# Weight stream of a hybrid encoder layer: at most two units under way from the down projection on

## The chip, the cores and the metric

The kernel runs on the 8 cores of one Trainium2 chip. Every core runs the same program on its own 32 of the 256 positions, and no core speaks with another. The metric is the device time of the slowest core, in microseconds (us).

## What is computed

One layer over 256 positions of width 2048, in float32: a projection, a convolution group and a state-space group side by side, an output projection, and a gated feed-forward part. Cut to what matters here:

```python
h = rmsnorm(x, norm_mix_pre[l])
proj = h @ w_in[l]                       # GLU a, gate, z, xBC, dt
...                                      # convolution group u, state-space group y
mix = jnp.concatenate([u, y], axis=-1) @ w_out[l]
x = x + rmsnorm(mix, norm_mix_post[l])
h = rmsnorm(x, norm_ffn_pre[l])
f = (jax.nn.silu(h @ w_gate[l]) * (h @ w_up[l])) @ w_down[l]
x = x + rmsnorm(f, norm_ffn_post[l])
```

The feed-forward width is 5632. All weights together are some 200 MB, and every core reads all of them once.

## The kernel before, in words

**The weights as one stream.** The host lays every weight matrix out as *units* of [128 partitions x up to 4096 numbers], each contiguous in HBM; a full unit is 2 MB. SBUF holds a ring of 8 slots (`ring`, `SLOTS`). A list `stream` names all units in the order in which they are used: 20 units of the input projection (`MIX_ORDER`), 8 of the output projection (from `AT_OUT`), 48 of the gate and up projections in three passes over the feed-forward columns (`AT_FFN`; 32 full ones, then 16 of 1.5 MB), and the down projection from `AT_DOWN` on: 20 full units, three of 1 MB (`w_last`) and two of 0.5 MB (`w_end`), one for each half of the output columns.

**Who issues.** SyncE issues the loads of x and of the dt weights, then loops over `stream` (lines 283 to 286). From the ninth unit on it waits until TensorE has finished the unit that held the slot before (`multiplied`), and issues one DMA for the unit. After the loop it waits for the first half of the result and stores it (line 288); ScalarE stores the other half (line 484).

**How a landing is counted.** Each slot has a semaphore `unit_loaded[slot]`. A DMA is spread over 16 DMA engines, each of which adds one when its share has landed, so a unit n has landed on all of them when the semaphore of its slot stands at 16 x (n // 8) + 16. TensorE waits for that before it multiplies (`unit`). The DMA engines take their shares of the queued units in turn and do not wait for each other.

**What uses it.** TensorE multiplies unit by unit: `column_blocks` (line 766), `glu_unit` (744), `c_unit`, `z_unit`, then `row_product` (884) for the output projection, the gate/up loop (942), and `row_product` again for the down projection, with the core's 32 rows as the stationary operand in four column tiles of 32. Behind the last unit, ScalarE squares the sums (447), TensorE joins them over the tiles (893), ScalarE takes the root (453), VectorE the inverse (655) and the last scaling and addition (694), and the two stores follow. The order of the work is written out by hand; nothing plans it.

Of the kernel before, what the change touches and what calls it, by code (L numbers as in the profile page):

```python
# [53 lines left out]

UNIT = 4096
SLOTS = 8
GLU_K = UNIT // (2 * DC)
GLU_UNITS = KC // GLU_K
C_K = UNIT // (GROUPS * P)
# [35 lines left out]
def build(nc, x_win, x_own, params, post, w_dt, w_glu, w_c, w_blocks, w_z, w_out, w_ffn, w_down, w_last, w_end, out):  # L95
    ctx = ExitStack()
    with ctx:
# [12 lines left out]
        def keep(name, shape):  # L110
            return sb(name, shape)[0]

        def sem(name):
            return ctx.enter_context(nc.semaphore(name))

        ring = keep("ring", [P, SLOTS, UNIT])

# [72 lines left out]

        unit_loaded = [sem(f"unit_loaded{i}") for i in range(SLOTS)]
        multiplied = sem("multiplied")
# [49 lines left out]
        for w, (_, width), k in zip(w_ffn, PASSES, PASS_K):  # L242
            AT_FFN.append(len(stream))
            stream += [(w[n], k * 2 * TILES * width) for n in range(KC // k)]
        AT_DOWN = len(stream)
# [32 lines left out]
        @block.sync  # L278
        def _(sp):
            for h in range(WH):  # L280
                sp.dma_start(x_rows[:, h, :], x_win[h * P:(h + 1) * P, :]).then_inc(x_loaded[h], 16)
            sp.dma_start(dt_cols[:, :, :], w_dt).then_inc(dtw_loaded, 16)
            for n, (src, size) in enumerate(stream):
                if n >= SLOTS:
                    sp.wait_ge(multiplied, n - SLOTS + 1)
                sp.dma_start(ring[:, n % SLOTS, 0:size], src).then_inc(unit_loaded[n % SLOTS], 16)
            sp.wait_ge(out_made, 1)
            sp.dma_start(out[:, 0:RW // 2], h_row[:, 0:RW // 2]).then_inc(stored, 16)
            sp.wait_ge(stored, 16 * 2)
# [45 lines left out]
        def _(act):  # L335
# [107 lines left out]
            def row_squares(n, part, rows):  # L443

                sums, _, _ = row_stat(n)
                width = rows.shape[1]
                act.activation(sq_work[:, part * width:(part + 1) * width], rows, ACT.Square,  # L447
                               accum_out=sums[:, part:part + 1]).then_inc(sums_squared, 1)

            def row_root(n):  # L450
                _, rms, _ = row_stat(n)
                act.wait_ge(sums_joined, n + 1)
                act.activation(rms, ps[:, STAT_BANKS[n], n:n + 1], ACT.Sqrt, bias=eps, scale=1.0 / D).then_inc(rms_made, 1)
# [243 lines left out]
        def _(pe):  # L697
            def unit(n):

                pe.wait_ge(unit_loaded[n % SLOTS], 16 * (n // SLOTS) + 16)  # L700
                return ring[:, n % SLOTS, :]
# [34 lines left out]
            def glu_unit(n):  # L736

                w = unit(AT["glu", n]).rearrange("p (k g b j c) -> p k g b j c", k=GLU_K, g=2, b=NB, j=NT)
                for i in range(GLU_K):
                    k = GLU_K * n + i  # L740
                    for g in range(2):
# [305 lines left out]
```

## Time and profile before

| what | value |
|---|---|
| median of 2 runs | 605.55 us (603.72 to 607.39) |
| profiled execution, its own time | 605.32 us |
| its span on the slowest core (core 7) | 603.6 us |
| spans of the 8 cores | 599.7 to 603.6 us |
| data moved by the DMA queues of that core | 200.49 MB, mean 332 GB/s |
| TensorE matmul busy | 382.9 us, 63% |
| VectorE, ScalarE, GpSimd busy | 63.5, 54.2, 5.5 us |
| chain that ended last: DMA, TensorE, ScalarE | 72%, 26%, 1% |

The span runs from the first to the last instruction of a core; the execution's time has some 1.7 us around it. The *chain that ended last* is followed back from the last instruction: at each step to what released it. A *landing* is the moment at which a DMA's last engine has counted up. In a *window*, the DMA share is the mean busy share of the core's 16 DMA engines, and GB/s what they moved; a packet is booked where it starts, so in windows of a fraction of a microsecond both are coarse.

### The profile page before, as it was taken

The numbers are of one execution on the slowest core, as the hardware profiler recorded it, in microseconds if no ns is written. First come the engines' busy times: TensorE is split into PE (matmuls) and PEld (weight loads), VectorE is DVE, ScalarE is ACT, GpSimd is POOL, SyncE is SP. The second block draws the span as 40 slices with busy tenths as digits, with TensorE's granted clock in tenths as the row PEclk, the third lists the DMA queues.
The fourth block names the chain that finished last, engine by engine and source line by source line (L and its number), as shares of the span: only waits on it lengthen the run. The fifth ranks groups of instructions, "written<-read, shape, count | busy, mean of one in ns | idle before, by whom it ended". The sixth has DMA issues, their size and how long they took to land.

```text
span 603.6 us, 5545 instructions; the slowest of 8 cores (599.7 to 603.6 us)
## 1 busy us (share of the span) xinstructions
PE 382.9 (63%) x2541; PEld 171.0 (28%) x2541; DVE 63.5 (11%) x117; ACT 54.2 (9%) x107; POOL 5.5 (1%) x26
## 2 busy tenths in 40 slices
PE   2899999999964635445464554644545644645655
PEld 2758657587610101000010100111101212212222
DVE  1241011475301000000000000000000000000001
ACT  4242111311410100000000000000000100000000
POOL 3000000000000000000000000000000000000000
PEclk9999999999996776776867756677775766556577
DMA  8999999999999999999999999999999999999981
GB/s 266 334 343 338 343 340 343 341 342 343 339 343 343 341 342 346 346 341 345 342 341 346 344 344 341 338 339 346 346 342 349 338 345 339 342 339 347 344 310 43
DMA packets 15583, 200.49 MB, mean 332 GB/s; under 512 B 1732, under 2 KB 2244, under 8 KB 2632
## 3 DMA queue, kind: packets, MB, share of 16 engines
q1 hardware_dynamic: 15120, 199.50, 96.6%
q10 hardware_dynamic: 440, 0.64, 0.3%
q8 instruction: 20, 0.33, 0.2%
q14 instruction: 3, 0.02, 0.0%
HBM read 199.87 MB, written 0.26 MB: 332 GB/s over the span
## 4 chain that ended last, share of the span: by engine, by line
DMA 72%; PE 26%; ACT 1%; DVE 0%; issue 0%; DVEq 0%; SPq 0%
DMA ring<-in_w_ffn 42%; DMA ring<-in_w_down 15%; PE ps L766 12%; DMA ring<-in_w_out 7%; DMA ring<-in_w_last 6%; PE ps L744 5%; PE ps L942 3%; PE ps L884 2%; DMA x_rows<-in_x_win 2%; PE ps L821 1%; PE ps L754 1%; ACT x_t L356 0%; ACT xs_t L345 0%; PE ps L721 0%; PE ps L840 0%; PE ps L812 0%
## 5 line engine op out<-in xcount | busy, mean ns | idle before, releaser
L942 PE MATMUL ps<-ring,h_t 128*32 128x512 f32 (+1 forms) x768 | 136.6, 853 | 128.3 <-DMA ring<-in_w_ffn 127.5
L884 PE MATMUL ps<-ring,hid_t 128*32 128x256 f32 x704 | 74.3, 595 | 58.6 <-DMA ring<-in_w_down 56.8
L942 PEld LDWEIGHTS ps<-ring,h_t 128*32 128x32 f32 x768 | 25.9, 141 | 236.1 <-DMA ring<-in_w_ffn 186.3
L766 PE MATMUL ps<-x_t,ring 128*128 128x256 f32 x384 | 84.8, 380 | 0.0
L766 PEld LDWEIGHTS ps<-x_t,ring 128*128 128x128 f32 x384 | 72.4, 190 | 12.0 <-issue 2.1
L884 PEld LDWEIGHTS ps<-ring,hid_t 128*32 128x32 f32 x704 | 30.9, 158 | 101.8 <-DMA ring<-in_w_down 53.8
L681 DVE TENSOR_TENSOR hidden<-ps,silu_gate 128x512 f32<-128x512 f32 (+1 forms) x3 | 1.9, 647 | 264.2 <-PE ps L942 264.2
L744 PE MATMUL ps<-ring,x_t 128*64 128x512 f32 x128 | 28.3, 595 | 0.0
L475 ACT ACTIVATE silu_gate<-ps 128x512 f32<-128x512 f32 (+1 forms) x3 | 1.7, 561 | 239.4 <-PE ps L942 239.4
L884 PE MATMUL ps<-ring,y_t 128*32 128x512 f32 x64 | 11.8, 877 | 10.9 <-DMA ring<-in_w_out 10.9
L572 DVE SCALAR_TENSOR_TENSOR xs_t<-x_pad,par,xs_t 128x256 f32<-128x256 f32 x24 | 11.6, 484 | 47.7 <-ACT x_pad L378 47.1
L688 DVE TENSOR_TENSOR scaled<-ps,post_g 128x256 f32<-128x256 f32 x2 | 0.8, 424 | 132.9 <-ACT sq_work L447 132.9
L447 ACT ACTIVATE sq_work<-ps 128x256 f32<-128x256 f32 (+1 forms) x3 | 1.4, 454 | 147.2 <-PE ps L884 147.2
L744 PEld LDWEIGHTS ps<-ring,x_t 128*64 128x64 f32 x128 | 8.8, 137 | 17.7 <-issue 17.7
L712 PE MATMUL ps<-ident,x_rows 128*128 128x128 f32 x32 | 5.5, 347 | 12.4 <-DVE x_rows L493 12.4
L545 DVE TENSOR_TENSOR taps_prod<-u_near,par 128x992 f32<-128x992 f32 x8 | 9.5, 1190 | 3.5 <-ACT u_near L406 3.3
L549 DVE TENSOR_REDUCE u<-taps_prod 128x32 f32<-128x992 f32 x8 | 9.5, 1186 | 0.3
L376 ACT ACTIVATE xs_t<-ps,par 128x256 f32<-128x256 f32 x8 | 4.5, 564 | 46.7 <-PE ps L766 46.7
L712 PEld LDWEIGHTS ps<-ident,x_rows 128*128 128x128 f32 x32 | 5.0, 184 | 12.7 <-issue 11.6
L884 PEld LDWEIGHTS ps<-ring,y_t 128*32 128x32 f32 x64 | 2.2, 138 | 19.5 <-DMA ring<-in_w_out 13.7
L821 PE MATMUL ps<-ring,x_t 128*32 128x256 f32 x128 | 7.5, 381 | 0.0
L884 PE MATMUL ps<-ring,u 128*32 128x512 f32 x64 | 7.5, 595 | 0.0
(149 smaller groups left out, 143.2 us busy)
## 6 DMA issues: line engine op xcount, KB each, us to landing
ring<-in_w_ffn SPq DMA_DIRECT2D x32, 2048.0 KB, 46.3
ring<-in_w_down SPq DMA_DIRECT2D x20, 2048.0 KB, 46.2
ring<-in_w_ffn SPq DMA_DIRECT2D x16, 1536.0 KB, 35.6
ring<-in_w_glu SPq DMA_DIRECT2D x8, 2048.0 KB, 37.1
ring<-in_w_out SPq DMA_DIRECT2D x8, 2048.0 KB, 33.1
ring<-in_w_blocks SPq DMA_DIRECT2D x6, 2048.0 KB, 32.7
ring<-in_w_z SPq DMA_DIRECT2D x4, 2048.0 KB, 28.3
ring<-in_w_c SPq DMA_DIRECT2D x2, 2048.0 KB, 33.1
```

The source lines that it names most:

```text
L376: act.activation(dst, src, ACT.Identity, bias=pcol("xb", i), scale=pcol("xw", i * TAPS4 + TAPS4 - 1)).then_inc(x_first, 1)
L545: dve.tensor_tensor(taps_prod[:, :, :], windows(u_near[:, b, at:at + 1], [1, OWN], [1, TAPS]), pcol("dw_w", b * TAPS, TAPS).unsqueeze(1).t ...
L549: dve.tensor_reduce(u[:, b, :], taps_prod[:, :, :], AXIS_X, ALU.add).then_inc(conv_done, 1)
L572: dve.scalar_tensor_tensor(dst, x_pad[:, m % 2, k:k + WIN], pcol("xw", i * TAPS4 + k), dst, ALU.mult, ALU.add).then_inc(x_tap, 1)
L681: dve.tensor_tensor(hidden[:, i % 2, 0:width], ps[:, pass_banks(i)[1], 0:width], silu_gate[:, i % 2, 0:width], ALU.mult).then_inc(hid_made, 1)
L712: last = pe.transpose(ps[:, q, i * P:(i + 1) * P], x_rows[:, h, (k0 + i) * P:(k0 + i + 1) * P], ident[:, :])
L744: last = pe.matmul(near_tile(NB * g + b, j), x_t[:, k, WIN - NEAR:WIN], w[:, i, g, b, j, :], start=(k == 0), stop=(k == KC - 1))
L754: last = pe.matmul(near_tile(C_BANK, j)[:, 0:CW], x_t[:, k, WIN - NEAR:WIN], w[:, i, j, :], start=(k == 0), stop=(k == KC - 1))
L766: last = pe.matmul(ps[:, block_bank(m), 0:WIN], w[:, b, k, :], x_t[:, k, :], start=(k == 0), stop=(k == KC - 1))
L821: last = pe.matmul(tile(Z_BANK, j)[:, 0:GPT * GW], x_t[:, k, WIN - OWN:WIN], w[:, i, j * GPT * GW:(j + 1) * GPT * GW], start=(k == 0), sto ...
L884: last = pe.matmul(tile(bank, j)[:, 0:width], chunk, w[:, i, j, b, :], start=(first and i == 0), stop=(final and i == len(chunks) - 1))
L942: last = pe.matmul(tile(pass_banks(i)[g], j)[:, 0:width], h_t[:, k, :], w[:, q, g, j, :], start=(k == 0), stop=(k == KC - 1))
```

## The change

A constant `FLIGHT = 2` is added. In SyncE's loop, every unit n from `AT_DOWN` on (25 of them) first waits until unit n - 2 has landed on all 16 DMA engines; then come the old wait for the slot and the issue, both as before. Nothing else changes: the same units, sizes, order and slots.

```diff
 UNIT = 4096
 SLOTS = 8
+FLIGHT = 2
...
             for n, (src, size) in enumerate(stream):
+                if n >= AT_DOWN:
+                    landed = n - FLIGHT
+                    sp.wait_ge(unit_loaded[landed % SLOTS], 16 * (landed // SLOTS) + 16)
                 if n >= SLOTS:
                     sp.wait_ge(multiplied, n - SLOTS + 1)
                 sp.dma_start(ring[:, n % SLOTS, 0:size], src).then_inc(unit_loaded[n % SLOTS], 16)
```

## Rows read from the trace of the kernel before

**Rows 1.** The page's slices: GB/s in each of 40 slices.

```profile
GB/s 266 334 343 338 343 340 343 341 342 343 339 343 343 341 342 346 346 341 345 342 341 346 344 344 341 338 339 346 346 342 349 338 345 339 342 339 347 344 310 43
```

**Rows 2.** Windows of core 7: stretch, length, engines' busy us, PEclk, DMA share, GB/s.

```profile
30.00:210.00 180.00, 159.75 (x996) 99.72 (x994) 53.19 (x98) 37.59 (x73) 0.00 (x0) 0.94 1.00 342
...
465.00:580.00 115.00, 62.58 (x583) 25.17 (x579) 0.56 (x1) 1.98 (x3) 0.00 (x0) 0.61 1.00 342
```

**Rows 3.** Chain of waits of core 7, its end: start us, us, what.

```profile
460.86 44.92 DMA ring<-in_w_down
...
560.33 34.69 DMA ring<-in_w_last
595.01 0.14 issue
595.15 3.64 PE ps L884 x32
```

**Rows 4.** Timeline of TensorE, core 7: start us, us, line, operation, count, idle before.

```profile
458.01 2.79 PE L942 MATMUL ps<-ring,h_t 128*32 128x384 f32 x16 [1.52 <-DMA ring<-in_w_ffn]
462.54 2.79 PE L942 MATMUL ps<-ring,h_t 128*32 128x384 f32 x16 [1.74 <-DMA ring<-in_w_ffn]
468.95 3.60 PE L884 MATMUL ps<-ring,hid_t 128*32 128x256 f32 x32 [3.62 <-DMA ring<-in_w_down]
...
587.79 4.48 PE L884 MATMUL ps<-ring,hid_t 128*32 128x256 f32 x48 [2.38 <-DMA ring<-in_w_down]
```

**Rows 5.** Issues of line 286: timeline, the last one with its landing, the page's part 6.

```profile
432.05 109.44 SPq L286 DMA_DIRECT2D ring<-in_w_down  x20
...
L286 SPq DMA_DIRECT2D ring<-in_w_end x1: 327/327/327, 572.7 to 572.7; - x1
...
DMA to landing us min/median/max: 24.8/24.8/24.8
...
ring<-in_w_down SPq DMA_DIRECT2D x20, 2048.0 KB, 46.2
```

**Rows 6.** Windows of core 7 at the end; the two last columns are DMA share and GB/s.

```profile
588.00:590.00 2.00, 2.00 (x28) 1.39 (x24) 0.00 (x0) 0.00 (x0) 0.00 (x0) 0.61 0.28 115
592.00:594.00 2.00, 1.34 (x24) 0.50 (x16) 0.00 (x0) 0.00 (x0) 0.00 (x0) 1.00 0.06 25
584.00:597.50 13.50, 9.32 (x104) 4.71 (x96) 0.00 (x0) 0.00 (x0) 0.00 (x0) 0.75 0.30 110
```

**Rows 7.** First load: timeline, window, landing (line 281); then the store's landing (line 288).

```profile
0.81 0.85 SPq L281 DMA_DIRECT2D x_rows<-in_x_win  x2
...
1.40:1.60 0.20, 0.00 (x0) 0.00 (x0) 0.00 (x0) 0.00 (x0) 0.20 (x3) 1.00 0.00 0
1.60:1.80 0.20, 0.00 (x0) 0.00 (x0) 0.00 (x0) 0.00 (x0) 0.20 (x1) 1.00 0.34 41
...
DMA to landing us min/median/max: 6.8/8.8/10.8
...
DMA to landing us min/median/max: 1.8/1.8/1.8
```

**Rows 8.** Windows of core 0 (two rows), core 1, core 6, core 7 (two rows).

```profile
586.00:590.00 4.00, 3.40 (x33) 1.82 (x37) 0.00 (x0) 0.00 (x0) 0.00 (x0) 0.50 0.90 341
584.00:598.00 14.00, 8.94 (x102) 4.27 (x99) 0.70 (x2) 0.95 (x4) 0.00 (x0) 0.71 0.51 190
...
584.00:598.00 14.00, 7.91 (x97) 3.96 (x97) 0.45 (x2) 0.95 (x4) 0.00 (x0) 0.88 0.38 143
...
584.00:598.00 14.00, 9.56 (x100) 4.36 (x100) 0.85 (x2) 1.13 (x5) 0.00 (x0) 0.73 0.44 163
...
586.00:590.00 4.00, 2.21 (x28) 1.57 (x32) 0.00 (x0) 0.00 (x0) 0.00 (x0) 0.80 0.44 164
584.00:598.00 14.00, 9.82 (x108) 4.95 (x104) 0.00 (x0) 0.07 (x1) 0.00 (x0) 0.74 0.29 106
```

**Rows 9.** Chain of waits of core 0 behind its last landing.

```profile
596.52 0.67 PE ps L884 x8
```

## The prediction, made before the changed kernel ran

> **What bounds the kernel now.** I read the page's slices first. The data rate stands between 334 and 349 GB/s from the second slice to the last but two; only the last two fall off (310, then 43) [rows 1]. The windows add the share of DMA time: 1.00 at 342 GB/s both from 30 to 210 us and from 465 to 580 [rows 2]. So the 16 DMA engines never lack work; at the 343 GB/s of most slices each moves 343/16 = 21.4 GB/s; a unit of 2 MB (131,072 bytes on each engine) takes 131,072/21.4 = 6.1 us. The chain of waits then says what ends last: in its end, from 460.86 us on, it is long DMA pieces (44.92 and 34.69 us are shown) with one unit's matmuls between them, and after the last landing only matmuls, the norm and the store [rows 3]. TensorE waits for each unit: in the down projection it needs 3.60 us of work per unit of 6.1 [rows 4]. The weight stream is the bound.
>
> Now the end. The last whole unit of the down projection is taken up at 587.79, so it landed at 587.7 [rows 4]. The last piece (half a megabyte) is issued at 572.7 and lands 24.8 us later, at 597.5 [rows 5]. Between these two landings lie three pieces of 1 MB and two of 0.5 MB, 4 MB in all, 262,144 bytes on each engine. At 21.4 GB/s that is 12.25 us; it took 9.8. The windows show why: the DMA share is down to 0.28 from 588 to 590 us and stands at 0.06, which is one engine of 16, from 592 [rows 6]. The engines do not finish together. One engine is far behind, and because the others have nothing left it now runs at 262,144/9.8 = 26.7 GB/s. From 584 to 597.5 the mean share is 0.30 [rows 6], so the mean engine was done 0.70 x 13.5 = 9.5 us before the last one. This lag is what the change touches.
>
> **The change part by part.** It adds one wait on SyncE ahead of each of the 25 issues from the down projection on, and moves those issues later. A wait costs the engine nothing that matters: nothing is queued behind it on SyncE but the same stream and the first half of the store, and the store needs the last unit anyway. Three effects are left.
>
> (a) *The switch.* Now the first down unit is issued at 432.05 [rows 5]. With the wait it goes out when the last unit but one of the third gate/up pass has landed, at 458.0, and that pass's last unit lands at 462.5 [rows 4]. I call R the time from a landing to the first data of the unit that it releases. Ends for R: from below, the first load of the kernel is issued at 0.81 and no packet starts before the window 1.60 to 1.80 [rows 7], 0.9 us; with 0.14 us from a landing to the engine's reaction [rows 3], R = 1.0. From above, that first 1 MB load has landed 6.8 us after its issue [rows 7], of which 1.05 MB at 343 GB/s is 3.1, so R = 3.7 + 0.14 = 3.9, with all loads of the start in its way. The 128 KB store at the end takes 1.8 us from issue to landing [rows 7], R = 2.0 with the 0.14. I take 2.0, as most nearly one issue by itself, and keep 1.0 and 3.9. The new data then start at 460.0, on all engines.
>
> How far are engines apart at 458? If the lag has grown evenly, it is 458/590 = 0.78 of its final size: the mean engine of core 7 finishes its gate/up work 0.78 x 9.5 = 7.4 us before 462.5, at 455.1, the fastest (0.78 x 13.5) at 452. From 452 to 460 the mean engine is idle 4.9 of 8 us, busy share 0.4; on core 6, whose last engine lags less (share 0.44 over 14 us, [rows 8]), it is about 0.7. What does the slow engine gain from idle neighbours? In the eight cores' windows 586 to 590 the mean share is 0.70 and the mean rate 263 GB/s, that is 263/(0.70 x 16) = 23.5 GB/s per busy engine (the first and last of the eight are in [rows 8]); alone it is 26.7. At a share between 0.4 and 0.7 I take 24.5: the slow engine gains 8 x (24.5/21.4 - 1) = 1.2 us. Bounds: 0, and 8 x (26.7/21.4 - 1) = 2.0. So the slow engine ends the pass at 461.3 and all the others, restarted together at 460.0, lead it by 1.3 us instead of 7 to 10.
>
> (b) *The 19 further whole units.* A unit is issued when the one two before it has landed, and the slowest engine then still has a whole unit of 6.1 us to move. It does not run dry while R is under 6.1; a faster engine does not while its lead is under 6.1 - 2.0 = 4.1 us. The lead of 1.3 grows by 9.5 x 128/590 = 2.1, to about 3.4. So nobody idles, the rate stays 343 GB/s, and the slow engine's pace is as before. The last whole unit lands at 587.7 - 1.2 = 586.5. This also shows the point of the whole sum: the end is set by the slow engine's bytes over its rate, and that rate rises only while others are idle. The change moves their idle time from the end to the switch; it does not add to it.
>
> (c) *The tail.* The slow engine again has 262,144 bytes to move, now with the others only some 3 us ahead. In pieces of 1 MB (about 3 us) the lead that needs no waiting is 3 - 2 = 1 us, so the others idle part of the time; I take the rate measured at share 0.70, 23.5 GB/s: 2.8 us per 1 MB piece. They land at 2.8, 5.6 and 8.4 us after the last whole unit, the first half megabyte at 9.8. The second is issued at 8.4, its data start at 10.4, 0.6 us after the engine ran dry, and it lands at 11.8. Today the last landing comes at 9.8. Then 586.5 + 11.8 = 598.3, plus 0.14 and the 0.67 us of 8 matmuls that core 0 shows behind its last landing [rows 9]: 599.1. Core 7 now ends its matmuls at 598.81, as its pieces come in a bunch (32 matmuls in 3.64 us, [rows 3]).
>
> Sum: -1.2 (switch) + 2.0 (tail) - 0.5 (no bunch) = +0.3 us. The profiled execution took 605.3, its span 603.6 and 1.7 around it; with +0.3 it is 605.6. The median of the runs is 605.55, 0.2 above, so the forecast is **605.9 us**, no change that can be told. Ends: switch 2.0 and a tail as short as today's 9.8 give 596.3 instead of 598.8, 603.1 us; switch 0 and R = 3.9 in the tail give the pieces at 2.6, 6.5, 9.1, 11.7 and 14.3 us and 602.8 instead of 598.8, 609.5 us.
>
> The Trainium skill, "DMA: Bandwidth & Descriptors", section "Latency and other measured facts", speaks against such a short queue: it has an HBM access at 0.2 us on average but at 2 us under high load. By that page, as an estimate, R would be 2.8, the last piece would land at 12.6 instead of 11.8 and the time would be 606.7; no row here shows the latency under load.
>
> **Rivals.**
>
> *Balanced finish (faster).* The 21.4 GB/s are a share of a limit common to two cores (I take 0 with 1 and 6 with 7), and what leading engines leave goes to the slow one at once. Then all engines end together: cores 6 and 7 have (163 + 106) x 14 = 3.77 MB left at 584 us, cores 0 and 1 (190 + 143) x 14 = 4.66 MB [rows 8]; at 2 x 343 GB/s these end at 589.5 and 590.8. With 0.8 us behind it core 0's matmuls end at 591.6 instead of core 7's 598.8: -7.2 us, 598.3 us. For it: the flat 343, though an engine alone reaches 26.7. Against it: 26.7 is also the most that one engine shows. It makes up 0.2 us per us, so 7 us of lag need some 30 us of idle neighbours, and the switch gives 8; at share 0.70 the row gives 23.5, not 26.7.
>
> The Trainium skill, "HBM Reference", section "Specifications (TRN2)", has this rule: two cores share the bandwidth of a stack, 358 GB/s each, and one streaming alone reaches about 425, bounded by its 16 engines. By that rule freed bandwidth does reach the neighbour; the trace agrees on the ends, 343 in the slices and 26.7 x 16 = 427 for a lone engine, and differs in between as said.
>
> *Late issue (slower).* R under full load is longer than a piece lasts. It decides from R above 1.4 us for the last half megabyte, above 2.8 for the 1 MB pieces, above 6.1 for whole units. At R = 3.9 the place is the tail, and the price the upper end above: 609.5 us. Above 6.1 two units would take R + 6.1 instead of 12.2, so each whole unit pays half of R - 6.1: at R = 7.4 that is 19 x 0.65 = 12 us, 2%. For it: no row shows a landing followed by a load under this load. Against it: 3.9 is already the upper end from the start of the kernel, and nothing lies between it and 6.1.
>
> *The wait does nothing.* Excluded: a down unit now lands 46.2 us after its issue [rows 5], nearly four times the 12.2 us that two units last.
>
> **How the numbers follow.** Forecast (own range 603 to 609) 0.69, balanced finish 0.12, late issue in the tail 0.15, late issue for whole units 0.04. The range of 600 to 611 takes in the forecast, the late tail and partly balanced finishes; it leaves out the full balanced finish and the starved stage. Two per cent, about what a measurement of this kernel can tell from no change, is 12 us: faster than 593.4 needs more than the whole lag, 0.02; slower than 617.7 is the starved stage, 0.04; 0.94 between.
>
> **What would show it.** Issue to landing of the down units falls from 46 to about 12 us. Just before 460 us the DMA share has a hole, 0.4 to 0.7 for some 8 us on each core. After it the rate is 343 again up to 586, which step (b) needs; a lower plateau is the starved stage. At the end the share falls from 1 to 0 in some 5 us rather than 13, but the last landing stays at 596 to 599 us. If it is at 591 to 593, step (a) undervalued what the slow engine gains; if there are gaps between the last five landings beyond 0.6 us, R was too short.

## The result and the profile after

The changed kernel took 613.22 us in the median of 17 runs, the kernel before 605.89 in 16. The ratio is 1.0111 (95% interval 1.0081 to 1.0141): slower by 6.7 us (4.9 to 8.5). The forecast was 605.9 us with a range up to 611, so both are missed. The profiled execution took 616.8 us, 3.6 above the median; it spans 615.0 us on core 0, and 602.1 to 609.5 on the others. Slow executions, in which the cores of a die run together at a lower granted clock, are left out of every ratio and average here and below.

The slices of the changed kernel, core 0 (busy tenths of the DMA engines, GB/s), against [rows 1]:

```profile
DMA  8999999999999999999999999999979999999984
...
GB/s 246 325 342 332 345 340 344 338 342 331 339 340 343 337 340 351 341 339 347 339 338 341 339 339 339 334 342 339 332 268 293 324 341 342 319 319 327 316 296 150
```

Three things are new. Two slices at 268 and 293 GB/s stand where the wait begins (from 446 us on). Behind them some slices have 316 to 327 instead of 340. And the last two, with 296 and 150, are a longer, thinner tail. The issues of the down projection (SyncE's line, KB each, median us from issue to landing), against [rows 5]:

```profile
ring<-in_w_down SPq DMA_DIRECT2D x20, 2048.0 KB, 13.2
...
ring<-in_w_last SPq DMA_DIRECT2D x3, 1024.0 KB, 5.2
ring<-in_w_end SPq DMA_DIRECT2D x2, 512.0 KB, 4.8
```

The wait does what it says: a down unit lands 13.2 us after its issue instead of 46.2.

**The switch.** Windows of core 0 around it (the two last columns are DMA share and GB/s):

```profile
440.00:450.00 10.00, 4.55 (x40) 0.83 (x32) 0.00 (x0) 0.00 (x0) 0.00 (x0) 0.84 0.99 344
450.00:458.00 8.00, 4.28 (x32) 1.01 (x32) 0.00 (x0) 0.00 (x0) 0.00 (x0) 0.68 0.85 312
458.00:462.00 4.00, 1.50 (x16) 0.42 (x16) 0.00 (x0) 0.00 (x0) 0.00 (x0) 1.00 0.12 52
462.00:464.00 2.00, 0.22 (x4) 0.16 (x8) 0.00 (x0) 0.00 (x0) 0.00 (x0) 1.00 1.05 354
```

The engines that lead run dry one after the other, and from 458 to 462 us two of 16 are busy (a share of 0.12). This is the hole that step (a) foresaw.

**The whole units.** The same columns for cores 0, 1 and 3 in the down projection, against the second of [rows 2]:

```profile
core 0: us, PE busy (x) PEld busy (x) DVE busy (x) ACT busy (x) POOL busy (x), PEclk, DMA share, GB/s
470.00:580.00 110.00, 56.67 (x547) 23.05 (x547) 0.00 (x0) 1.98 (x3) 0.00 (x0) 0.64 0.99 327
...
core 1: us, PE busy (x) PEld busy (x) DVE busy (x) ACT busy (x) POOL busy (x), PEclk, DMA share, GB/s
470.00:580.00 110.00, 55.09 (x544) 22.32 (x544) 0.00 (x0) 0.64 (x2) 0.00 (x0) 0.64 0.97 323
...
core 3: us, PE busy (x) PEld busy (x) DVE busy (x) ACT busy (x) POOL busy (x), PEclk, DMA share, GB/s
470.00:580.00 110.00, 56.83 (x568) 23.72 (x572) 0.00 (x0) 1.81 (x3) 0.00 (x0) 0.66 1.00 340
```

Core 3 moves 340 GB/s as before, cores 0 and 1 only 327 and 323, at shares of 0.99 and 0.97. The prediction's step (b) had 343 on all. Idle engines are the smaller part of it on core 0: 327/(0.99 x 16) is 20.6 GB/s per busy engine, where the kernel before has 21.4.

**The tail.** The chain of waits of core 0 at its end (start us, us, what):

```profile
589.70 8.08 DMA ring<-in_w_last
...
597.79 5.25 DMA ring<-in_w_last
...
603.05 5.53 DMA ring<-in_w_end
...
608.59 0.14 issue
...
608.72 1.12 PE ps L888 x8
```

This is a ladder of issues, which [rows 3] did not have: the first 1 MB piece, the third one that its landing releases (5.25 us), the last half megabyte that this releases (5.53 us), then matmuls. The last step takes 3.4 to 5.5 us on the eight cores, 4.5 on average; I had 3.4.

Counting the landings of the two traces, averaged over the eight cores: from the last whole unit to the last landing 10.6 us before and 13.9 after; in the 19 units ahead of it 6.20 us a unit before, and after it 6.22 to 6.28 on five cores and 6.51 to 6.60 on cores 0, 1 and 5. Step by step, on the mean core: from the landing of the 60th unit of the stream (the last gate/up unit of 2 MB) to that of the first down unit 80.0 us before and 78.6 after; over the 19 units behind it 117.8 and 120.8; in the tail 10.6 and 13.9. That is -1.4, +3.0 and +3.3, together +4.9 us.

The same counts say how far the engines of a core are apart: the time from the first to the sixteenth count of one unit. From the third to the last whole down unit the largest is 6.0, 6.3 and 6.6 us on cores 0, 1 and 5, the three that lose rate, and 2.8 to 4.3 us on the other five. In the kernel before it is 8.9 to 14.9 us on all eight, and there it costs no rate.

### The profile page after: what moved, and what is told of

It reads as the page before. It is cut to its first block, busy times and chain, and to the rows that moved or that the text cites. A ratio compares the mean times of both kernels' runs of the same rounds, so it can differ in the third digit from the quotient of the medians.

```text
span 615.0 us, 5570 instructions; the slowest of 8 cores (602.1 to 615.0 us)
## 1 busy us (share of the span) xinstructions
PE 383.5 (62%) x2541; PEld 171.2 (28%) x2541; DVE 63.7 (10%) x117; ACT 54.4 (9%) x107; POOL 5.5 (1%) x26
## 4 chain that ended last, share of the span: by engine, by line
DMA 74%; PE 24%; ACT 1%; DVE 0%; issue 0%; DVEq 0%; SPq 0%
DMA ring<-in_w_ffn 42%; DMA ring<-in_w_down 21%; PE ps L770 11%; DMA ring<-in_w_out 6%; PE ps L748 5%; PE ps L946 3%; DMA ring<-in_w_last 2%; DMA x_rows<-in_x_win 2%; PE ps L825 1%; PE ps L758 1%; DMA ring<-in_w_end 1%; PE ps L888 1%; PE ps L716 0%; ACT xs_t L349 0%; PE ps L725 0%; PE ps L844 0%
## 5 line engine op out<-in xcount | busy, mean ns | idle before, releaser
L946 PE MATMUL ps<-ring,h_t 128*32 128x512 f32 (+1 forms) x768 | 138.4, 861 | 127.0 <-DMA ring<-in_w_ffn 126.2
L888 PE MATMUL ps<-ring,hid_t 128*32 128x256 f32 x704 | 71.5, 573 | 72.2 <-DMA ring<-in_w_down 65.9
L888 PEld LDWEIGHTS ps<-ring,hid_t 128*32 128x32 f32 x704 | 29.3, 152 | 113.7 <-DMA ring<-in_w_down 60.7
L888 PE MATMUL ps<-ring,y_t 128*32 128x512 f32 x64 | 10.6, 790 | 8.5 <-DMA ring<-in_w_out 8.0
L716 PE MATMUL ps<-ident,x_rows 128*128 128x128 f32 x32 | 7.3, 423 | 13.7 <-DVE x_rows L497 13.7
L716 PEld LDWEIGHTS ps<-ident,x_rows 128*128 128x128 f32 x32 | 6.6, 227 | 14.0 <-issue 12.5
L758 PE MATMUL ps<-ring,x_t 128*64 128x256 f32 x64 | 7.3, 381 | 0.0
## 6 DMA issues: line engine op xcount, KB each, us to landing
ring<-in_w_ffn SPq DMA_DIRECT2D x32, 2048.0 KB, 46.2
ring<-in_w_down SPq DMA_DIRECT2D x20, 2048.0 KB, 13.2
```

Of the source, the lines that this page charges most:

```text
L716: last = pe.transpose(ps[:, q, i * P:(i + 1) * P], x_rows[:, h, (k0 + i) * P:(k0 + i + 1) * P], ident[:, :])
L758: last = pe.matmul(near_tile(C_BANK, j)[:, 0:CW], x_t[:, k, WIN - NEAR:WIN], w[:, i, j, :], start=(k == 0), stop=(k == KC - 1))
L888: last = pe.matmul(tile(bank, j)[:, 0:width], chunk, w[:, i, j, b, :], start=(first and i == 0), stop=(final and i == len(chunks) - 1))
L946: last = pe.matmul(tile(pass_banks(i)[g], j)[:, 0:width], h_t[:, k, :], w[:, q, g, j, :], start=(k == 0), stop=(k == KC - 1))
```

## The experiments

Theory T: the pieces of the tail wait for their issues. Theory S: with two units under way all engines are held to the slowest; a fast engine may lead by what is queued behind the landed unit less R, 6.1 - 2 = 4.1 us, and then idles; with a deep queue the engines' slow and fast stretches even out. Its rivals: the hole of the switch costs by itself; a short queue is moved less efficiently, however far engines are apart (Q). Ratios are to the kernel before on the same chip. "Mean core" is the mean of the eight spans, as a difference from the kernel before, and "slowest" the slowest core's distance behind that mean. Both are averages over executions.

| run | wait | ratio (95% interval) | mean core, us | slowest, us |
|---|---|---|---|---|
| e1 | two, whole units alone | 1.0058 (1.0030 to 1.0086) | +2.0 | 4.3, before 2.7 |
| e2 | two, last five pieces alone | 1.0037 (1.0011 to 1.0063) | +2.3 | 2.7, before 2.7 |
| e3 | once, at the first down unit | 1.0019 (0.9996 to 1.0041) | +1.2 | 2.7, before 2.7 |
| e4 | four | 0.9984 (0.9960 to 1.0009) | -0.5 | 2.3, before 2.7 |
| e5 | three | 0.9994 (0.9965 to 1.0024) | -0.5 | 3.2, before 2.9 |
| e6 | two, from the ninth unit on | 1.0125 (1.0082 to 1.0168) | +7.3 | 4.2, before 2.9 |
| e8 | three, last five pieces alone | 0.9984 (0.9962 to 1.0007) | -0.8 | 2.6, before 2.9 |
| e13 | none, units in two pieces | 1.0008 (0.9993 to 1.0022) | +1.0 | 1.8, before 2.2 |
| e14 | four pieces of 1 MB | 1.0024 (1.0008 to 1.0040) | +1.7 | 2.3, before 2.2 |
| e15 | three pieces of 1 MB | 1.0045 (1.0028 to 1.0062) | +2.3 | 2.6, before 2.2 |
| e16 | two whole units (e1 again) | 1.0048 (1.0021 to 1.0075) | +1.6 | 3.9, before 2.2 |

**e1: the wait ahead of whole units alone.**

```diff
-                if n >= AT_DOWN:
+                if AT_DOWN <= n < AT_DOWN + DOWN_FULL:
```

> The wait stands only ahead of the 20 whole units of the down projection; the five last pieces go out as soon as their slot is free. Theory T (late issue in the tail): in the changed kernel 13 to 15 us lie between the last whole unit's landing and the last landing, against 10 to 11.4 before, because the pieces wait for an issue. Then this run gives those 3 us back, the last landing comes about 11 us after the last whole unit, and the time is about 609 to 610. Theory P (some cores move whole units more slowly while only two are under way, 6.5 us a unit against 6.2, 19 units, up to 6 us on the worst core): this remains, 609 or more, and cores differ by 8 us or more as in the changed kernel. If P is wrong and T is all, the time is 606.

Measured 608.63 us. About half of the loss stays, and with it the spread of the cores. In its profile core 6 is the slow one; the window 470 to 580:

```profile
470.00:580.00 110.00, 55.17 (x535) 22.29 (x535) 0.00 (x0) 1.98 (x3) 0.00 (x0) 0.61 0.97 320
```

Which cores it hits changes: 0, 1 and 5 in the first profile, 6 and 7 here (320 and 328 GB/s, the others 339 to 343). Again they are the ones whose engines come furthest apart within a unit, 6.2 and 5.5 us at most, against 2.7 to 4.9 on the other six. Twice both hit cores are ones that the prediction took for neighbours on one memory; whether one core's loss comes from the other was not tested.

**e2: ahead of the five last pieces alone.**

```diff
-                if n >= AT_DOWN:
+                if n >= AT_DOWN + DOWN_FULL:
```

> The wait stands only ahead of the five last pieces (three of 1 MB, two of 0.5 MB). Theory T: the full price of the tail, 3 us or more from the last whole unit to the last landing, so 609 to 610, with cores as close to each other as before (4 us). Theory P: no slower plateau here, so nothing of P's 4 to 6 us on the worst core; if P is all, 606.

Measured 606.82 us, 2.2 us slower, all of it in the mean core, and none in the distance of the slowest. The ladder stands in the chain of its slowest core:

```profile
577.86 7.64 DMA ring<-in_w_last
...
585.51 7.30 DMA ring<-in_w_last
...
592.83 5.54 DMA ring<-in_w_end
```

T's ladder is there, at a price of 2.2 us rather than 3 or more; from the last whole unit to the last landing 14.2 us pass on the mean core, against 10.6, and 1.3 of these 3.6 us come back ahead of it (116.5 against 117.8 us for the 19 whole units), as leading engines idle while the last of them lands. e1 and e2 together give +0.95% of the +1.11%, within the intervals.

**e3: one wait, ahead of the first down unit.**

```diff
-                if n >= AT_DOWN:
+                if n == AT_DOWN:
```

> One wait only, ahead of the first down unit; from then on the queue fills up to eight units again. It shows the switch by itself. By the prediction's step (a) the slow engine gains 1 to 2 us there and the first down unit lands earlier by that, while the engines then run together and the tail, with the others only a few us ahead, takes about 12 us instead of 10 to 11: sum near zero, 605 to 607. A theory by which the switch itself costs (an idle hole that is not given back) gives 608 or more. Theory P needs the short queue for a slower plateau, so here it expects 6.2 us a unit on every core; if cores differ in the plateau here too, it is the engines' running in step and not the short queue that slows them.

Measured 605.60 us, ratio 1.0019 with 1 inside the interval: no gain, and at most 2.5 us of loss. Windows 470 to 570 of the first and the last core (the other six lie between 340 and 343 GB/s):

```profile
470.00:570.00 100.00, 51.93 (x512) 20.97 (x512) 0.00 (x0) 1.03 (x2) 0.00 (x0) 0.65 1.00 344
...
470.00:570.00 100.00, 52.60 (x528) 21.65 (x516) 0.00 (x0) 0.00 (x0) 0.00 (x0) 0.66 1.00 341
```

Engines that have just been put in step keep the full rate as long as the queue is deep. So being in step is not what slows the whole units. The landings show what becomes of the switch, on the mean core: the first down unit comes 78.6 us behind the 60th unit, as in the changed kernel (79.0 in e1, 79.2 in e16), where the kernel before needs 80.0. But the second takes 6.9 us instead of 6.4, and the tail 11.8 instead of 10.6, so that the last landing comes 208.4 us behind the 60th unit in both kernels.

**e4: four under way.** `FLIGHT = 4`.

> At most four units under way instead of two, from the down projection on. Theory T: four pieces of 1 and 0.5 MB last 8 us or more, longer than any issue takes, so the tail is as before and about 606. Theory P, if it is the engine's running dry or running out of queued work: gone too, 606, cores within 4 us. A theory by which any wait for all engines slows the stream keeps 610 or more.

Measured 604.45 us; no difference can be told.

**e5: three under way.** `FLIGHT = 3`.

> At most three units under way from the down projection on. Theory S (all engines are held to the slowest one of the last few units: with two under way a fast engine may lead by 6.1 - 2 = 4 us before it idles, and in the changed kernel the 16 counts of one unit on the slow cores come 4 to 6 us apart; which engine is slow changes, and a deep queue evens that out): with three under way the room is 10 us, more than any such spread outside the switch, so every core moves whole units in 6.2 us again, cores end within 5 us, and the tail costs at most 1 us: 604.5 to 606. A theory by which a short queue itself makes the transfers less efficient expects part of the loss to stay: a slow core above 6.3 us a unit, 607 or more.

Measured 605.55 us; no difference can be told, though the wait does act (issue to landing, against 13.2 with two):

```profile
ring<-in_w_down SPq DMA_DIRECT2D x20, 2048.0 KB, 18.7
...
ring<-in_w_end SPq DMA_DIRECT2D x2, 512.0 KB, 5.6
```

**e8: three under way, the five last pieces alone.** The condition of e2, `FLIGHT = 3`.

> The wait only ahead of the five last pieces, at most three under way instead of two. Theory T (R is longer than what the engines still have queued): behind each release now lie at least 1.5 MB or 3.8 us on the slowest engine for the last half megabyte (1.5 us before), 6 us for the 1 MB pieces. So the last piece follows the one before in 1.3 us, not in 2 to 4, the tail is 10.5 to 12 us instead of 13 to 15, and the time is 604.5 to 605.5. If any wait in the tail costs by itself, 606.8 as with two.

Measured 605.14 us: the price of e2 is gone. The chain of core 0 has two steps with the tail's pieces, where every core of e2 has three:

```profile
576.62 11.33 DMA ring<-in_w_last
...
587.96 4.96 DMA ring<-in_w_end
```

**e6: two under way from the ninth unit on.**

```diff
-                if n >= AT_DOWN:
+                if n >= SLOTS:
```

> The wait for unit n - 2 stands ahead of every unit from the ninth on, so 93 units instead of 25. Theory S: the loss of whole units grows with their number. In the changed kernel it is 0 to 0.4 us a unit by core, on average about 0.1 to 0.15; over some 90 units the average core loses 9 to 14 us and the slowest 15 to 30, so 620 to 640, and the lag between engines stays under 5 us everywhere. A theory by which only the switch or the tail costs expects 609 to 613, as in the changed kernel.

Measured 614.90 us: 1.0125, hardly more than with 25 units, and below what S expected. The windows of its slowest core, 30 to 210, 210 to 460 and 470 to 580 us:

```profile
30.00:210.00 180.00, 162.48 (x994) 103.34 (x996) 53.38 (x99) 38.89 (x74) 0.00 (x0) 0.92 1.00 328
...
210.00:460.00 250.00, 135.74 (x720) 26.23 (x716) 1.38 (x2) 2.39 (x4) 0.00 (x0) 0.64 1.00 337
...
470.00:580.00 110.00, 59.10 (x559) 23.69 (x559) 0.56 (x1) 1.98 (x3) 0.00 (x0) 0.59 1.00 342
```

The loss stands in the first third (328 GB/s against 342, some 7 us), about half as much in the second stretch (337), and none in the down projection, where the changed kernel had its own. On the other cores the first third has 330 to 340 GB/s, in the kernel before 339 to 342. So the loss of a unit is not a constant that can be multiplied by their number. And the share is 1.00 in all three windows: what is lost there is lost by engines that count as busy, 328/16 = 20.5 GB/s each. Both parts of S as I had put it, the price by number and the loss by idling, fall here.

**e7: one unit under way.** `FLIGHT = 1`; one run, a measurement of R.

> One unit under way from the down projection on. This measures R, the time from a landing to the data that it releases, under the load of the other cores: each whole unit takes R plus its transfer. With R = 2 and 131,072 bytes on each engine at 21.4 to 26.7 GB/s (6.1 to 4.9 us) a unit takes 6.9 to 8.1 us; with R = 3.9, 8.8 to 10. For 19 units that is +13 to +36 us at R = 2, +50 to +72 at R = 3.9. The last half megabyte, released and moved by itself, lands R + 1.3 after its release: 3.3 or 5.2.

662.09 us. Two steps of the chain of core 0, then issues and their landings, then the window 480 to 600 of its slowest core:

```profile
602.02 7.89 DMA ring<-in_w_down
...
609.93 7.85 DMA ring<-in_w_down
```

```profile
ring<-in_w_down SPq DMA_DIRECT2D x20, 2048.0 KB, 8.0
...
ring<-in_w_last SPq DMA_DIRECT2D x3, 1024.0 KB, 4.8
```

```profile
480.00:600.00 120.00, 51.39 (x464) 20.12 (x468) 0.00 (x0) 0.00 (x0) 0.00 (x0) 0.64 0.68 246
```

A whole unit alone takes some 8 us (7.6 to 9.1 on core 0), in which the engines are busy 0.68 of the time and dry for about 2.6. A 1 MB piece lands 4.8 us after its issue, of which 65,536/26.7 = 2.5 is its transfer at the fastest rate that the prediction worked out, an estimate; 2.3 are left. Both figures are upper ends for R. The packets of this trace give it directly. Over the whole units of the eight cores the first packet starts 0.95 to 2.3 us behind the landing, and the first sixteen, one for each engine, start 1.7 to 1.9 us behind it on average: R = 1.7 to 1.9. These first sixteen packets then last 1.2 to 1.3 us each, the later ones of the unit 0.61 to 0.64. The cores move only 246 to 258 GB/s here; at the switch of the changed kernel, where the load is fuller, the first sixteen packets of the first down unit start 1.2 to 2.8 us behind the landing that releases it, 1.9 on the average of the eight cores. So R = 2.0 was right on average, but a restart costs an engine another 0.6 to 0.7 us, in which it counts as busy. The 3.9 of the rival is ruled out.

**e9 to e11: pieces of 1 MB for the whole units**, each with a semaphore of its own, and at most four, three or two pieces under way; the last five pieces are free as in e1.

```diff
+                for b in range(2):
+                    m, half = divmod(2 * (n - AT_DOWN) + b - PIECES, 2)
+                    m += AT_DOWN
...
+                    at = slice(b * UNIT // 2, (b + 1) * UNIT // 2)
+                    sp.dma_start(ring[:, n % SLOTS, at], src[:, at]).then_inc(...)
```

> Each whole unit of the down projection is loaded as two pieces of 1 MB, and at most four such pieces (the same 4 MB as two units) are under way; the five last pieces are not held back, as in the first experiment. Theory S (the engines are held to the slowest: a fast engine idles once its lead passes what is queued behind the landed piece, less R of about 2 us): the room for the lead is now three pieces, 9.2 - 2 = 7.2 us, instead of 4.1 with whole units, and since engines that start in step come at most 6 us apart, nothing is held: 6.2 us a unit on all cores, slowest core within 4 us of the mean, 604 to 606. Theory Q (few bytes queued are moved less efficiently, whatever the lead): 4 MB are under way as in the first experiment, so two or three cores lose 4 us or more again, 608 to 609.

> As the run before with at most three pieces of 1 MB. Theory S: the room for the lead is 6.1 - 2 = 4.1 us, as with two whole units, and the time is that of the first experiment, 607.5 to 609.5. Theory Q: only 3 MB under way instead of 4, worse than the first experiment, 610 or more.

> As before with at most two pieces of 1 MB. The room is 3.06 - 2 = 1 us, less than the packets' own scatter. Theory S: all cores are held all the time, every core is slower than 6.3 us a unit, by 0.3 to 1 us, 19 units: 612 to 625, and the engines of a unit land within 2 us of each other. A theory by which only one or two cores are hit by chance expects most cores at 6.2 us a unit still.

On this chip the kernel before itself took 607.65 to 624.02 us. Four pieces: 1.0006 (0.9956 to 1.0057); three: 1.0070 (1.0018 to 1.0123); two: 634.45 us, 1.0340 (1.0198 to 1.0481). Windows 480 to 600 with two pieces, cores 0, 4, 5 and 7:

```profile
480.00:600.00 120.00, 57.79 (x560) 27.57 (x564) 0.00 (x0) 0.39 (x2) 0.00 (x0) 0.71 0.97 304
...
480.00:600.00 120.00, 58.71 (x544) 27.85 (x544) 0.00 (x0) 0.00 (x0) 0.00 (x0) 0.70 0.93 299
...
480.00:600.00 120.00, 60.53 (x556) 27.18 (x551) 0.00 (x0) 0.00 (x0) 0.00 (x0) 0.57 0.96 303
...
480.00:600.00 120.00, 56.55 (x547) 26.62 (x547) 0.00 (x0) 1.98 (x3) 0.00 (x0) 0.68 0.97 302
```

With room for a lead of 1 us every core is at 295 to 304 GB/s, not one or two. That is what S said, though on two executions only. Idle time is not all of it: on core 4, 299/(0.93 x 16) = 20.1 GB/s per busy engine instead of 21.4. The intervals of four and three pieces overlap here.

**e12: the changed kernel again** on this chip.

> The changed kernel again, on the chip of these three: 611 to 613 by every theory; the slowest core 6 us or more behind the mean of the cores, if the loss of whole units hits one or two cores by chance, and other cores than in its first profile.

1.0050 (0.9990 to 1.0111), 619.03 us: unclear, since the chip's own scatter is as large. The slowest core was 3.4 us behind the mean and not the 6 or more that was expected; the kernel before has 4.7 on this chip.

**e13 to e16: the ladder again on a quiet chip**, with its zero (`PIECES = 14`, a wait that is never late) and with two whole units beside it.

> Each whole unit of the down projection is loaded as two pieces of 1 MB, and a piece waits only for the landing of the fourteenth before it, which is long there: the split by itself. Both theories: within 1 us of the kernel before, unless rows of 8 KB move less well than rows of 16 KB, which would show as more than 6.25 us a unit on all cores alike.

> At most four pieces of 1 MB under way, room for a lead of 7.2 us. Theory S: as e13 but for the switch, which e3 put at 1 us: ratio to the kernel before 1.000 to 1.003 beyond that of e13, and the slowest core no further behind the mean than in the kernel before. Theory Q (few bytes queued): the loss of e16, 1.004 to 1.008 beyond e13.

> At most three pieces of 1 MB under way, room 4.1 us, as with two whole units. Theory S: the ratio of e16, 1.004 to 1.008 beyond e13, and worse than e14. Theory Q: worse than e16, more than 1.008.

> The first experiment again beside these: two whole units under way, the last pieces free. 1.004 to 1.008 by every theory, the slowest core 4 us behind the mean of the cores instead of 2.7.

Without a wait 1.0008, with four pieces 1.0024, with three 1.0045, with two whole units 1.0048. Q had sized its loss: four pieces (4 MB queued) at 0.4 to 0.8% beyond e13, three (3 MB) at more than 0.8%. Measured are 0.16% and 0.37%, so Q as it was put falls. S is borne out in its order only: three pieces and two whole units (room 4.1 us each) come out alike, four pieces (room 7.2 us) lower, but the step from four to three is 0.9 us, -0.2 to +2.0 by the scatter of the executions. It is not shown that the loss follows the room and not the bytes.

Two things do not fit S. With whole units the loss sits in the slowest core (3.9 us behind the mean against 2.2 before), with three pieces in all cores alike. And in the profile of e15 no piece's counts are more than 4.0 us apart, under the room of 4.1, at shares of 1.00.

A part of the time lost by busy engines can be named. In the window 470 to 580 of the changed kernel 157, 157 and 133 packets of 16 KB last over 1.3 us on cores 0, 1 and 5, of some 2,170 each; on its other five it is 62 to 140, in the kernel before 46 to 74 on every core, in e1 165 and 134 on cores 6 and 7. That is how long packets last behind a restart in e7. So a fast engine that runs dry seems to pay twice, idle and then with a slow packet; since packets are not told apart by engine here, this stays an inference. It fits cores 0, 1 and 5 and e1. Whether it explains the first third of e6 and e15 is open.

## Why the prediction was wrong

**The switch (a), -1.2 us.** The hole is there, about as deep as said, and so is the gain: by the landings of the profiled executions the first down unit comes 1.4 us earlier in the changed kernel. By the prediction's terms e3 should give -0.3 us (-1.2, a tail of 11.2 against 9.8, -0.5 for the bunch) and gave +1.1 (-0.2 to +2.5). What is missing is small, and 0.6 of it is the second down unit.

**The whole units (b), 0 us: the step that failed.** It said that "nobody idles, the rate stays 343 GB/s, and the slow engine's pace is as before". Measured as e1 over e3, the whole units cost 0.0039 x 604.6 = 2.4 us in the time (0.5 to 4.3 by the scatter of the executions), and in the profile of the changed kernel 3.0 on the mean core, far more on some (323 GB/s on core 1, where 340 were held elsewhere). The step took the lag of core 7 at its end, spread it evenly over 590 us and found 2.1 us of growth, which with the 1.3 of the switch stays under the room of 4.1. That was the mean engine's growth. By step (a)'s own 13.5 us for the fastest engine it is 13.5 x 128/590 = 2.9, and 1.3 + 2.9 = 4.2 is already over the room. And an even growth is an average over time and cores: on core 5 the first and the sixteenth count of a unit were 4.5 us apart at the second down unit and 6.6 at the eighth. The time of the kernel is that of the slowest of eight cores, and a stretch in which one core's engines drift apart faster is enough. My reading is that a deep queue lets them catch up later, while with two under way each such stretch is paid at once, since the units that fast engines could have moved were not issued. For it speak the counts, on both profiles, and the graded runs (room 1 us: +3.4%; 4.1 us: +0.45 to 0.6%; 7.2 us: +0.24%, of which 0.08 is the split), though neighbours in this row are not told apart. Against it as a full account speak e6 and e15, which lose time at a share of 1.00. That two whole units under way cost what three do not is shown (e1, e16 against e5); by what mechanism is argued.

**The tail (c), +2.0 and -0.5 us.** The mechanism was right, the term too small: 13.9 us against 11.8, where the kernel before has 10.6 on the mean core and 9.8 on core 7. e2 puts the wait by itself at 2.2 us, e8 removes it by leaving one piece more under way. R was not the reason, though the prediction's own sign (gaps beyond 0.6 us between the last landings) would have put it down to R: it averages 1.7 to 1.9 in e7 and 1.9 at the switch, against 2.0. The pieces took longer than at my 23.5 GB/s per engine. Windows of core 2 in the changed kernel, 584 to 594 us in steps of 2:

```profile
584.00:586.00 2.00, 1.07 (x16) 0.50 (x16) 0.00 (x0) 0.00 (x0) 0.00 (x0) 1.00 0.95 401
586.00:588.00 2.00, 1.05 (x12) 0.68 (x16) 0.00 (x0) 0.00 (x0) 0.00 (x0) 0.56 1.07 336
588.00:590.00 2.00, 0.88 (x11) 0.00 (x1) 0.00 (x0) 0.00 (x0) 0.00 (x0) 0.50 0.93 244
590.00:592.00 2.00, 0.95 (x12) 0.57 (x16) 0.00 (x0) 0.00 (x0) 0.00 (x0) 0.50 0.72 201
592.00:594.00 2.00, 1.87 (x20) 0.34 (x12) 0.00 (x0) 0.07 (x1) 0.00 (x0) 0.50 0.86 213
```

Share and rate swing between 401 GB/s and 201: every few microseconds engines run dry and restart, and a share of 0.86 at 213 GB/s is 15.5 GB/s per busy engine, far below 23.5. The first packet behind a restart lasts 1.2 to 1.3 us instead of 0.6 in e7, and here an engine that has run dry begins its piece with one; that this is the whole of the 2.1 us missing is not shown. I had priced the pieces as a steady stream with one gap of 0.6 us.

**The rivals.** The balanced finish did not come, for the reason given: neither the switch alone (e3) nor a shared end (e4, e5, e8) gained anything that can be told from none. The late issue named the right place, the tail, but with a price from R = 3.9 us that e7 rules out. Neither it nor the forecast had the cost of holding a core to its slowest engine while R is well under a unit.

The Trainium skill, "DMA: Bandwidth & Descriptors", section "Latency and other measured facts", has an HBM access at 2 us under high load, and by it R was 2.8 as an estimate. e7 has 1.7 to 1.9 on average, under a lighter load of 246 to 258 GB/s a core, and the switch 1.9; the measurement decides, and not even 2.8, which puts the last piece at 12.6 us, gives the tail's 13.9.

The Trainium skill, "HBM Reference", section "Specifications (TRN2)", has two cores sharing the bandwidth of a stack. The trace agrees that more than an even share can be used for a moment, 401 GB/s on core 2 above; e3 shows that what the slow engine gains in the hole of the switch does not become time at the end.

**The sum.** e3 1.1, whole units 2.4, tail 2.2: 5.7 us, against 6.7 (4.9 to 8.5) measured. I had -1.2, 0, +1.5. By the landings of the profiled executions it is -1.4, +3.0 and +3.3 on the mean core; that the slowest core falls further behind the mean (4.6 us; 2.2 to 2.9 in the kernel before) adds about 2.

**The range.** The upper end of 611 was built from R alone. Any doubt about step (b), the only one with 19 units behind it, would have widened it: 0.1 us a unit is 2 us.

## What to carry to other kernels

A stream that the DMA engines move at their common limit needs enough queued that no engine has to wait for the slowest one. A way to price this is the room for a lead: what lies queued behind the landed transfer, less the time from a landing to new data (1.9 us on average here). With 4.1 us of room a loss was measured and with 10 us none; the rule itself is argued and leaves part of the loss open. Three or four units of 2 MB under way cost nothing that could be told, two cost 0.5% ahead of the tail and 0.4% in it, two of 1 MB 3.4%. Where a margin decides, take the fastest engine's lead and not the mean one's. Engines that finish 10 us apart look like waste, but putting them in step moves the idle time and does not remove it; and an average drift says little about the slowest of eight cores.

## What the runs showed of the hardware

- One core reached 401 GB/s for 2 us, where in the kernel before all cores streaming have 341 to 342 each (core 2 above, 584 to 586 us). What its neighbour did meanwhile is not shown.
- The 16 counts of one unit come 2.0 to 3.7 us apart for the first unit of the kernel before and 7.3 to 14.5 us for its last whole one; a wait on all 16 brings this down to 1.3 to 2.5 us.
- From a landing to the first packets of a DMA that it releases pass 1.7 to 1.9 us, as an average over 16 engines, with 246 to 258 GB/s on each core (e7), and 1.2 to 2.8 us at the switch of the changed kernel; in e7 the first packet of 16 KB lasts 1.2 to 1.3 us, the later ones 0.61 to 0.64.
- Two transfers of 1 MB under way give 295 to 304 GB/s, one of 2 MB 246 to 258, against 342 with a deep queue.
- One of the four chips of the experiments ran the same kernel before at 616 us in the median instead of 604 to 606, its executions 16 us apart; a difference of 0.5% could not be read there and could on the next chip.
